# Projections made ahead of attention, dealt out over 15 tile slots instead of 12

**Profile.** How to read it: one execution, slowest core, us unless ns; L and a number is a source line. 1 busy time by engine, 2 the same in 40 slices (tenths; PEclk the granted TensorE clock), 3 DMA queues, 4 the chain that set the end, 5 groups by cost and what they waited for, 6 DMA issues and landing times.

```text
span 340.0 us, 7064 instructions; the slowest of 8 cores (332.1 to 340.0 us)
## 1 busy us (share of the span) xinstructions
PE 281.6 (83%) x1726; PEld 134.3 (39%) x1726; DVE 200.2 (59%) x589; ACT 170.5 (50%) x329; POOL 185.2 (54%) x202
## 2 busy tenths in 40 slices
PE   0765897595649999999999999999999796978655
PEld 0512445241215445444545453544545332324321
DVE  1632774766338485858577685948585552627341
ACT  3430155536335658575666666665655744343520
POOL 2436574184684757483847557575737546263620
PEclk9999999896969999999999999999999967679987
DMA  6999829578997766677847475765627324040231
GB/s 187 272 333 338 254 91 292 176 133 280 278 240 229 176 144 176 156 199 127 227 116 218 126 201 120 227 96 159 145 61 145 90 87 134 22 151 36 62 94 64
DMA packets 64103, 56.61 MB, mean 167 GB/s; under 512 B 45408, under 2 KB 46528, under 8 KB 64064
## 3 DMA queue, kind: packets, MB, share of 16 engines
q1 hardware_dynamic: 64064, 56.16, 61.6%
HBM read 37.14 MB, written 8.39 MB: 134 GB/s over the span
## 4 chain that ended last, share of the span: by engine, by line
PE 51%; DVE 18%; DMA 10%; issue 10%; ACT 4%; POOL 3%; SPq 2%; DVEq 1%; POOLq 0%; ACTq 0%
PE p_b L413 37%; PE p_b L586 8%; DMA s_st<-w_in 4%; DMA s_st<-w_out 4%; PE p_b L491 2%; DVE s_ys L894 2%; DVE s_bst L883 2%; DVE s_par L865 2%; DVE s_xr L924 2%; DVE s_ssq L826 2%; DMA s_xs<-x 2%; DVE s_qkn L836 2%; DVE s_mixed L917 1%; ACT s_xn L654 1%; PE p_b L518 1%
## 5 line engine op out<-in xcount | busy, mean ns | idle before, releaser
L413 PE MATMUL p_b<-s_w_in_bf,s_xT 128*128 128x512 bf16 (+1 forms) x768 | 183.5, 389 | 18.1 <-DVE s_t L813 6.5
L413 PEld LDWEIGHTS p_b<-s_w_in_bf,s_xT 128*128 128x128 bf16 x768 | 73.8, 103 | 99.8 <-issue 47.1
L586 PE MATMUL p_b<-s_w_out_bf,s_mT 128*128 128x512 bf16 x256 | 60.8, 392 | 3.7 <-DMA s_mT<-s_mixed 3.7
L1092 POOL TENSOR_TENSOR s_mixed<-s_ys,s_gates 128x512 bf16<-128x512 f32 x16 | 20.3, 1267 | 63.3 <-ACT s_gates L721 63.3
L735 ACT ACTIVATE s_Pff<-p_b,s_mtmp 128x512 f32<-128x512 f32 x62 | 40.9, 685 | 26.1 <-POOL s_Pbf L1083 26.0
L1083 POOL TENSOR_TENSOR s_Pbf<-s_Pff,s_EBc 128x512 bf16<-128x512 f32 x32 | 39.9, 1268 | 24.1 <-ACT s_Pff L735 24.1
L586 PEld LDWEIGHTS p_b<-s_w_out_bf,s_mT 128*128 128x128 bf16 x256 | 25.5, 100 | 36.4 <-issue 8.3
L1083 POOL TENSOR_TENSOR s_Pbf<-s_Pff,s_EBp 128x512 bf16<-128x512 f32 x30 | 37.5, 1272 | 0.0
L735 ACT ACT_TABLE_LOAD x15 | 19.2, 1283 | 33.8 <-PE p_b L491 33.8
L851 DVE TENSOR_TENSOR s_sT<-p_b,s_par 128x256 bf16<-128x256 f32 x32 | 12.1, 419 | 40.5 <-PE p_b L518 40.5
L1061 POOL TENSOR_SCALAR s_xn<-s_xs,s_ss 128x1024 bf16<-128x1024 f32 x16 | 18.9, 1182 | 21.4 <-ACT s_ss L662 21.4
(11 more groups left out here) (93 smaller groups left out, 337.2 us busy)
## 6 DMA issues: line engine op xcount, KB each, us to landing
s_xs<-x SPq DMA_DIRECT2D x16, 512.0 KB, 5.2
s_xr<-x SPq DMA_DIRECT2D x16, 512.0 KB, 5.4
out<-s_xr SPq DMA_DIRECT2D x32, 256.0 KB, 2.3
s_st<-w_in SPq DMA_DIRECT2D x14, 512.0 KB, 9.6
s_rt<-rope SPq DMA_DIRECT2D x16, 256.0 KB, 5.3
s_st<-w_out SPq DMA_DIRECT2D x6, 512.0 KB, 12.5
s_xr<-w_in SPq DMA_DIRECT2D x5, 512.0 KB, 15.5
s_xr<-w_out SPq DMA_DIRECT2D x2, 512.0 KB, 11.2
```

Source lines behind the costliest of these rows:

```text
L413: ins = pe.matmul(out[:, 0:n], xT[t % NXT][:, c, :], w_in_bf[:, c, c0:c0 + n], start=c == 0, stop=c == 7)
L586: ins = pe.matmul(B_O[hf][:, :], mT[t % 2][:, c, :], w_out_bf[:, c, hf * 512:(hf + 1) * 512], start=c == 0, stop=c == 7)
L1092: pool.tensor_tensor(mixed[:, 0:512], ybuf, gate_r, ALU.mult).then_inc(g_mr, 1)
```

**Old kernel.**

| what | before |
|---|---|
| median of 3 runs | 339.82 us (338.38 to 340.01) |
| profiled execution, its time / span of its slowest core | 341.53 / 340.0 us |
| spans of the 8 cores | 332.1 to 340.0 us |
| TensorE busy | 281.6 us, 83% |
| VectorE, GpSimd, ScalarE busy | 200.2, 185.2, 170.5 us |
| granted TensorE clock, 115 to 255 us | 1.00 |
| granted TensorE clock, 255 to 272, 272 to 289, 289 to 306, 306 to 323, 323 to 340 us | 0.97, 0.70, 0.73, 1.00, 0.77 |
| TensorE busy in 235 to 255 us / in 272 to 289 us | 19.70 of 20 / 13.50 of 17 us |

**Task.**

```python
h = rms_norm(x, norm_w)
rq, rk, rv, rg, sq, sk, sv, sg = split(h @ w_in, [256, 256, 512, 512, 512, 128, 128, 512])
rq, rk = rotary(rq), rotary(rk)
ro = group_norm(retention(rq, rk, rv)) * ret_norm_w * silu(rg)     # 4 heads, chunks of 128
# window of 128: each block of 128 sees itself and the block before; q and k have an RMSNorm by head
so = sliding_window_attention(rms(sq), rms(sk), sv, sinks, rel_bias) * silu(sg)
x = x + concat(ro, so) @ w_out
```

**Patch.** The four units of each tile 4 to 15 form one list in order of tile, and the list is dealt out over slots 0 to 14, three or four units in a slot and two in slot 14. A slot has four places for units. Slots 0, 6 and 12 get `qk v sq`; 1 and 7 `skv qk v sq`; 2, 8 and 13 `skv qk v`; 3 `sq skv qk v`; 4 and 9 `sq skv qk`; 5 and 11 `v sq skv`; 10 `v sq skv qk`; 14 `sq skv`; 15 nothing. All five programs take the units at their places. The norms of q and k, one pair of ScalarE instructions before, become one pair each, and the work that follows a unit (sum, norm, scaling) follows its place; what follows the fourth place stands at the start of the next slot. The banks stay as they were.

```diff
@@ -93,6 +93,33 @@
     rope = np.stack([np.cos(ang)[:, None, :] * s[:, :, None], np.sin(ang)[:, None, :] * s[:, :, None]], axis=1)
     c["rope"] = rope.reshape(SEQ, 512).astype(np.float32)
     return c
+
+
+
+UNITS = [(kind, f) for f in range(LEAD, NT) for kind in ("qk", "v", "sq", "skv")]
+
+
+def slot_units():
+
+    work = {"qk": 2, "v": 2, "sq": 2, "skv": 1}
+    early, total = UNITS[:-2], sum(work[kind] for kind, _ in UNITS[:-2])
+    slots, done, t = [[] for _ in range(NT)], 0, 0
+    for unit in early:
+        while t < NT - 3 and (len(slots[t]) == 4 or done * (NT - 2) >= (t + 1) * total):
+            t += 1
+        slots[t].append(unit)
+        done += work[unit[0]]
+    slots[NT - 2] = UNITS[-2:]
+    return slots
+
+
+SLOT_UNITS = slot_units()
+
+
+def unit_at(t, place):
+
+    units = SLOT_UNITS[t] if 0 <= t < NT else []
+    return units[place] if place < len(units) else (None, None)
 
 
 def n_scores(t):
@@ sync program @@
             load_xr(0)
             load_rot(5)
             load_w(1, 512)
+            def turn_unit(t, place):
+                kind, f = unit_at(t, place)
+                if kind == "qk":
+                    turn_qk(f)
+                if kind == "skv":
+                    turn_qn(f)
+
             for t in range(NT):
-                f = t + LEAD
+                turn_unit(t - 1, 3)
                 if t > 0:
                     turn_swa(t - 1)
                 if t + 7 < NT:
@@ -370,15 +404,15 @@
                     load_rot(t + 6)
                 if t + 1 < NT:
                     load_xr(t + 1)
-                if f < NT:
-                    turn_qk(f)
-                if f + 2 < NT:
-                    turn_x(f + 2)
+                turn_unit(t, 0)
+                turn_unit(t, 1)
+                for kind, f in SLOT_UNITS[t]:
+                    if kind == "qk" and f + 2 < NT:
+                        turn_x(f + 2)
+                turn_unit(t, 2)
                 if t > 0:
                     store(t - 1, 0)
                 turn_ret(t)
-                if f < NT:
-                    turn_qn(f)
                 if t > 0:
                     store(t - 1, 1)
             turn_swa(NT - 1)
@@ -613,29 +647,35 @@
                 proj_skv(f)
             transpose_qn(0)
             transpose_x(LEAD)
+            def proj_unit(t, place):
+                kind, f = unit_at(t, place)
+                if kind == "qk":
+                    proj_qk(f)
+                if kind == "v":
+                    proj_v(f)
+                if kind == "sq":
+                    proj_sq(f)
+                if kind == "skv":
+                    proj_skv(f)
+
             for t in range(NT):
-                f = t + LEAD
-                if f < NT:
-                    proj_qk(f)
+                proj_unit(t, 0)
                 if t == 0:
                     transpose_qn(1)
                     transpose_qn(2)
                 scores_cur(t)
-                if f < NT:
-                    proj_v(f)
+                proj_unit(t, 1)
                 if t == 0:
                     transpose_qn(3)
                 if t > 0:
                     scores_prev(t)
                 proj_rg(t)
                 ret_scores(t)
-                if f < NT:
-                    proj_sq(f)
+                proj_unit(t, 2)
                 if t + 1 < NT:
                     ret_state(t)
                 ret_out(t)
-                if f < NT:
-                    proj_skv(f)
+                proj_unit(t, 3)
                 proj_sg(t)
                 if t > 0:
                     out_proj(t - 1, 0)
@@ -694,15 +734,23 @@
                 act.activation(vext[f % 6][:, :, 0:64], b_skv(f)[:, 128:256].rearrange("p (g d) -> p g d", g=2),
                                AF.Copy).then_inc(a_vx, 1)
 
-            def qk_norm(f):
+            def q_norm(f):
                 act.wait_ge(v_redq, f + 1)
-                act.wait_ge(v_redk, f + 1)
-                act.activation(ssq[f % 5][:, 10:20], ssq[f % 5][:, 0:10], AF.Ln, bias=eps6[:, 0:1],
+                act.activation(ssq[f % 5][:, 10:18], ssq[f % 5][:, 0:8], AF.Ln, bias=eps6[:, 0:1],
                                scale=1.0 / 64).then_inc(a_lnq, 1)
                 act.wait_ge(a_lnq, f + 1)
                 if f > 4:
+                    act.wait_ge(v_qn, f - 4)
+                act.activation(ssq[f % 5][:, 20:28], ssq[f % 5][:, 10:18], AF.Exp, scale=-0.5).then_inc(a_rq, 1)
+
+            def k_norm(f):
+                act.wait_ge(v_redk, f + 1)
+                act.activation(ssq[f % 5][:, 18:20], ssq[f % 5][:, 8:10], AF.Ln, bias=eps6[:, 0:1],
+                               scale=1.0 / 64).then_inc(a_lnk, 1)
+                act.wait_ge(a_lnk, f + 1)
+                if f > 4:
                     act.wait_ge(v_kn, 2 * f - 8)
-                act.activation(ssq[f % 5][:, 20:30], ssq[f % 5][:, 10:20], AF.Exp, scale=-0.5).then_inc(a_rq, 1)
+                act.activation(ssq[f % 5][:, 28:30], ssq[f % 5][:, 18:20], AF.Exp, scale=-0.5).then_inc(a_rk, 1)
 
             def copy_qkT(f):
                 act.wait_ge(p_tqk, f + 1)
@@ -770,22 +819,40 @@
                     copy_qnT(f - 1)
             norm_stat(5)
             copy_qnT(3)
-            for t in range(NT):
-                f = t + LEAD
-                exps(t, 0)
-                if f < NT:
+            def take_unit(t, place):
+
+                kind, f = unit_at(t, place)
+                if kind == "v":
                     copy_v(f)
-                if t > 0:
-                    exps(t, 1)
-                if f + 2 < NT:
-                    norm_stat(f + 2)
-                if f < NT:
+                if kind == "sq":
                     square_q(f)
+                if kind == "skv":
                     square_k(f)
                     copy_sv(f)
+
+            def norm_unit(t, place):
+                kind, f = unit_at(t, place)
+                if kind == "sq":
+                    q_norm(f)
+                if kind == "skv":
+                    k_norm(f)
+
+            for t in range(NT):
+                norm_unit(t - 1, 3)
+                take_unit(t, 0)
+                exps(t, 0)
+                norm_unit(t, 0)
+                take_unit(t, 1)
+                if t > 0:
+                    exps(t, 1)
+                norm_unit(t, 1)
+                take_unit(t, 2)
+                for kind, f in SLOT_UNITS[t]:
+                    if kind == "qk" and f + 2 < NT:
+                        norm_stat(f + 2)
+                norm_unit(t, 2)
                 gn_norm(t)
-                if f < NT:
-                    qk_norm(f)
+                take_unit(t, 3)
                 gate_ret(t)
                 gate_swa(t)
 
@@ -815,7 +882,7 @@
             def sum_k(f):
                 dve.wait_ge(a_sqk, f + 1)
                 if f > 4:
-                    dve.wait_ge(a_lnq, f - 4)
+                    dve.wait_ge(a_lnk, f - 4)
                 dve.tensor_reduce(ssq[f % 5][:, 8:10], sqj[:, 512:640].rearrange("p (h d) -> p h d", h=2), AX.X,
                                   ALU.add).then_inc(v_redk, 1)
 
@@ -826,15 +893,22 @@
                 dve.tensor_reduce(ssq[f % 5][:, 0:8], sqj[:, 0:512].rearrange("p (h d) -> p h d", h=8), AX.X,
                                   ALU.add).then_inc(v_redq, 1)
 
-            def scale_qk(f):
-                dve.wait_ge(a_rq, f + 1)
+            def qkn_free(f):
+
                 if 1 < f < LEAD + 2:
                     dve.wait_ge(p_tqn, f - 1)
                 if f >= LEAD + 2:
                     wait_qnT(dve, f - 2)
+
+            def scale_q(f):
+                dve.wait_ge(a_rq, f + 1)
+                qkn_free(f)
                 rrq = ssq[f % 5][:, 20:28].rearrange("p (g h) -> p h g", g=2).unsqueeze(3).to_broadcast([128, 4, 2, 64])
                 dve.tensor_tensor(qkn[f % 2][:, 0:512].rearrange("p (h g d) -> p h g d", h=4, g=2),
                                   b_sq(f)[:, :].rearrange("p (g h d) -> p h g d", g=2, h=4), rrq, ALU.mult).then_inc(v_qn, 1)
+
+            def scale_k(f):
+                dve.wait_ge(a_rk, f + 1)
                 if f == 0:
                     dve.wait_ge(v_kwq, 2)
                 for g in range(2):
@@ VectorE program @@
...
+            def take_unit(t, place):
+                kind, f = unit_at(t, place)
+                if kind == "qk":
+                    rotate(f)
+                if kind == "sq":
+                    sum_q(f)
+                if kind == "skv":
+                    sum_k(f)
+
+            def scale_unit(t, place):
+                kind, f = unit_at(t, place)
+                if kind == "sq":
+                    scale_q(f)
+                if kind == "skv":
+                    scale_k(f)
+
             for t in range(NT):
-                f = t + LEAD
-                if f < NT:
-                    rotate(f)
+                scale_unit(t - 1, 3)
+                take_unit(t, 0)
+                scale_unit(t, 0)
+                take_unit(t, 1)
                 if t == 0:
```

(87 more changed lines are left out.)

**Forecast.** TensorE was taken to bound the stretch where the change acts: 339.8 us, less 20.0 lost in slots 12 to 14, plus 13.1 of new waits, gives 332.9; forecast 333.0 us, between 326.0 and 338.5.

**Outcome.** Slower: a run takes 1.6% more time than it did.

| | before | after |
|---|---|---|
| median | 339.48 us (4 runs) | 346.04 us (343.38 to 348.98, 4 runs) |
| after / before | | 1.0156, 95% interval 1.0105 to 1.0208 |
| profiled execution, its time / span of its slowest core | 341.53 / 340.0 us | 343.38 / 341.8 us |
| TensorE, VectorE, ScalarE busy in that span | 281.6, 200.2, 170.5 us | 276.0, 200.7, 177.0 us |

The forecast was 333.0 us. A slot is counted from the last attention matmul of the slot before it to its own.

What follows compares the result with a forecast made beforehand.

Steps and rivals of the forecast that it cites:

- The loss in the tail: Slots 12 to 14: 46.7 us against 3 x 8.9 us of TensorE work, 20.0 us lost, which projections moved there fill.
- The waits at bank 0: q/k projection waits for q's scaling in slots 2, 8 (2.6 us each); q's bank is wanted early in 3, 4, 9 (1.2).
- The 2.4 us forecast for slots 7 and 13: Slots 7 and 13: k's scaling and the rotation stand before VectorE's masking, about 1.2 us each.
- the 1.9 us of slot 14: Slot 14: it has no projection at the third place, which costs 1.9 us.
- the list of new waits: Costs of the move in slots 2, 3, 4, 7, 8, 9, 13 and 14: 5.2, 3.6, 2.4 and 1.9, together 13.1 us.
- the forecast's sum: Whole kernel: 339.8 - 20.0 + 13.1 = 332.9 us.
- The rival of the prediction: New waits pile up on VectorE and ScalarE, lower mid-kernel clock: 1.6 us more in each of 13 slots, 354 us; slower 0.09.

**Why the prediction was wrong.**

**Main cause.** Most slots now hold less TensorE work, but VectorE's way to the residual, behind which the second half of the attention waits for its PSUM bank, did not shorten with it. In slot 5 TensorE reaches the attention 13.4 us after the slot's start, 15.3 before; the residual starts after 14.1 us, 14.7 before. So the attention waits: 7.0 us in slots 2 to 14, none before. On VectorE's way stand scalings and sums for coming tiles, which the new dealing puts ahead of the retention state, the normalisation and the residual, and VectorE stops at them for ScalarE's norms. With only the order of work on VectorE and ScalarE changed, so that this work stands behind, the residual of slot 5 starts after 12.7 us, the waits fall to 2.8 us, and the new dealing is level with the old kernel timed beside it (340.50 us each, ratio 1.0003 instead of 1.0156). This is the difference between slower and no change. That it brings no gain even then goes with the waits of the q/k projections for q's scaling, 10.4 us, 2.4 before, which use up what the fuller tail gives. This last part is argued from the waits: no run takes them away with the retention's gate kept.

**The loss in the tail: right.** The prediction read 20.0 us lost in slots 12 to 14, from 46.7 us for 26.7 us of TensorE work. The waits there for the mixing are gone after, and the granted clock is 1.00 in slots 13 and 14, where it was 0.70 and 0.88.

**The waits at bank 0: right where they were looked for.** A q/k projection waits there until q's scaling has emptied the bank. The prediction said 2.6 us in slots 2 and 8 and 1.2 us in slots 3, 4 and 9, 8.8 in all. Measured: 2.4, 2.8 and three times 1.2, 8.9 in all. It missed a sixth wait of the same kind, 1.5 us in slot 10, where the q/k projection at the fourth place waits for the q of the second. The 2.4 us forecast for slots 7 and 13 did not come; the 1.9 us of slot 14 came as 1.7.

**The failing step: the list of new waits, 13.1 us.** The measured total is 19.1 us. Every wait in the list was one of a projection or of the masking. That attention itself could wait was not asked, though TensorE would reach it earlier in a slot with fewer projections while the residual stands behind all that work in VectorE's fixed order; 7.0 us were left out. The Trainium skill says of VectorE's queue that it "is one in-order queue" (DVE: scalar operands, raw-bit mode, write accounting and state across instructions, section 5). The trace agrees: TensorE had the input of slot 5's state update ready at 167.2 us, but the update started at 169.1, after the scaling ahead of it, which stood 1.42 us for ScalarE.

**Smaller terms left out.** On the slowest cores slots 2 to 15 went from 216.3 to 219.7 us; the forecast's sum has them 6.9 us shorter, 10.3 us away. The waits above make 6.0 of this. By the prediction's own figures (8.9 us of TensorE work in a slot, 1.83 or 0.92 us a projection) slots 3 to 14 take 4.2 us more than their work and their waits together, where slots 3 to 10 took 1.4 us more before: an estimate, and its cause stays open. The granted clock costs about 1.4 us in slot 2 of this core (17.9 against 16.5 us on the others) and 1.2 in slot 15, now the only slot without projections (0.88 where it had 1.00, 14.0 us instead of 12.8). One narrow projection, 0.9 us, moved from slot 1 into slot 2; slot 1 ends 0.9 us earlier on this core, so the whole does not lose by it. The other way, the sum had left in 2.4 us of old waits at bank 0, which went.

**The rival of the prediction, half right.** It held that new waits in most slots would pile up through the fixed order on VectorE and ScalarE; that is what came. It also held that the granted clock would fall in the middle; in the profile that shows in slot 2 of the slowest core (0.91, 17.9 us) and in slot 8 of two others (0.90 and 0.91, 17.8 and 18.1 us); all other cores took 16.5 us there.

**Split norms and ScalarE.** They cost nothing that shows: put alone into the old kernel they gave 338.48 us, ratio 0.9996 (0.9937 to 1.0055), with ScalarE busy for 176.5 us instead of 170.5.

**What stays open.** The bank: with a bank of its own for q's projection, and the retention's gate left out to get it, the new dealing took 338.39 us and the old one 334.10 (ratios 1.0018 and 0.9871). With the scalings moved back as well the new dealing took 333.19 us (0.9855), no more than level with the old one so changed. Waits moved on instead of going away (7.0 us at the residual became 9.4). Of the old kernel's gain 4.2 us lie in slots 12 to 14, which make no projections ahead, so it is not the price of the bank's waits alone; the bank and what is left out are not parted. A bank of its own together with the full reordering was not tried, so whether the dealing would then beat the old kernel is not shown. Of the time between the medians, slots 2 to 15 of the profiled pair show 4.0 us in the mean of the eight cores, which is within the interval of the ratio (3.6 to 7.1 us).

**What to carry to other kernels.**

Work that is spread over more stages takes its followers along: list for each engine with a fixed order what now stands ahead of the step that frees the bottleneck's next buffer, not only whom the moved work waits for. A gap on the bottleneck counts as won only if each stage's other chain, from the last input to the last buffer freed, fits in the shorter stage. When one wait is taken away, read the next one in the same stage before counting the gain.

**What the runs showed of the hardware.**

- In the old kernel slots 2 and 11 and slots 3 to 10 hold the same work. The first two, without a listed wait of TensorE, took 15.3 us; the others, with one of 0.30 us each, 15.8: here a wait cost more than the wait column says.
- The granted clock fell to 0.70 in a slot of 17.0 us whose waits of TensorE were 0.5, 2.3 and 0.7 us. Slot 2 of after, with waits of 2.4 and 0.3 us, ran at 0.91 on one core and took 17.9 us there, 16.5 on the seven others; slot 8, with one of 2.8 us, took 17.8 and 18.1 us on two cores and 16.5 on six. The clock of a stretch with the same waits differs by core.
